# DeltaNet's triangular inverse in a hybrid attention layer stack: block doubling with both directions packed into one square, in place of powers and Newton steps

## Chip, cores and metric

The kernel runs on one core of a Trainium2 chip. The metric is the device time of one execution in microseconds (us), median of the runs. TensorE (PE) multiplies, VectorE (DVE), ScalarE (ACT) and GpSimd (POOL) do the rest, and SyncE (SP) issues the loads of weights. Each engine runs its own list of instructions in order and waits on semaphores that the others count up.

## The reference

Two layers over 128 context and 256 latent tokens, width 2048. Layer 0 is neighbourhood attention, layer 1 is gated DeltaNet with 16 key heads, 32 value heads of 128 and two directions. For each head, chunk and direction it solves a unit triangular system:

```python
decay = jnp.exp(jnp.where(incl, gc[..., :, None] - gc[..., None, :], -jnp.inf))
kb = k * beta[..., None]
a_mat = (jnp.where(strict, jnp.einsum('bhnid,bhnjd->bhnij', kb, k) * decay, 0.0)
         + jnp.eye(DN_CHUNK, dtype=jnp.float32))
rhs = jnp.concatenate([v * beta[..., None], kb * jnp.exp(gc)[..., None]], axis=-1)
sol = lax.linalg.triangular_solve(a_mat, rhs, left_side=True, lower=True, unit_diagonal=True)
```

The backward direction is the same on the reversed sequence, so its matrix is upper triangular in the order of the tokens. The kernel uses chunks of 128 tokens, three of them (CHUNKS): one of context, two of latents. It forms the inverse of the 128x128 matrices itself, four per chunk and key head (two directions times two value heads, index u).

## The kernel before

**Stages.** After the attention layer (phases na, out0) come `ba` (gates), `dnP` (projection of the first key head), `dn0` (a loop of 8 turns), `outA`, `dn1` (7 turns), `dnE` (the last head, with nothing beside it) and `outB`. A turn of dn0 or dn1 does the DeltaNet chain of one key head and, spread between the steps of that chain, the projection of the next head: 96 parts (12 halves of weights of 8 parts), each of three matmuls of 384 columns (`multiply`, L445 to L447), for float32 is split into a high and a low piece.

**The list.** `merge` deals the 96 parts out over the chain: before an entry with `seen` weight so far stand int(seen * 96 / (total + 2)) parts. The result, DN_PLAN, is walked by PE, ACT, DVE and POOL alike (the four functions `dn`), each taking what is its own from an entry. So the order of an entry's work on an engine is the order in the list.

**What a part brings to the other engines.** At the first part of each half ACT makes w_hi of the half three ahead (`split_hi`, L405), then, at some halves, evicts a projected tile into `padded`; DVE then makes w_lo = raw - w_hi (`split_lo`, L413), which waits for w_hi. From half 4 on, at every second part of the first ten of each sixteen, DVE does one of five taps of the short convolution (L1262, L1264).

**The chain.** In order: `norms` (sums of squares of q and k on PE; logarithm and exponential on ACT), `decay`, `broad`, `unit` (DVE), `gram` for each chunk (on PE k times k, k times q and the turned k; on DVE the masked gram L1278, then four products `c` L1285 and the masked decay L1292), `values`, the inversion, `recall`, `apply`, `state`, `out`, `squares`, `out_norm`.

**The inversion before** (INVERT; PE in `invert`, L766 and L774). Stage for stage, and in each for chunks 0, 1, 2: `ct` turns c; POOL takes the diagonal blocks of 16 (`near`, L1490) and DVE those of the turned one (L1338) and adds the identity (L1339); p2, p4, p8 and their turned ones are powers, x1 to x3 multiply them up to the inverse of the blocks; `xt0` turns it; three Newton steps t, xn, xt extend it to the whole; `res` (float32) and `xf` correct it. Each product is a group of four 128x128 matmuls into one bank of 512 columns, `res` eight. The bank is evicted by ACT (L934) or DVE (L1343, L1347, L1351). Four banks are used in turn (`ring`), and a product waits until the reader of the product four before it is done (`ring_free`).

Of the kernel before, what the change touches and what calls it, by code (L numbers as in the profile page):

```python
# [31 lines left out]
P = 128  # L32
# [30 lines left out]
CONSTS = ["ident", "ones", "lt", "gt", "le", "ge", "near", "grid"]  # L63


def shape_constants():

    m, i = np.arange(P)[:, None], np.arange(P)[None, :]
    grid = np.zeros((P, P), np.float32)
    col, key = np.arange(P)[:, None] % GRID_W, np.arange(GRID_W)[None, :]  # L70
    first = np.clip(col - WIN_C // 2, 0, GRID_W - WIN_C)
    grid[:, :GRID_W] = np.where((key >= first) & (key < first + WIN_C), 0.0, MASKED)
    tables = {"ident": m == i, "ones": m >= 0, "le": m <= i, "ge": m >= i, "gt": m > i, "lt": m < i,
              "near": m // 16 == i // 16, "grid": grid}
    return np.concatenate([np.broadcast_to(tables[n], (P, P)).astype(np.float32) for n in CONSTS], axis=1)

# [77 lines left out]
READ_BY_SCALAR = {"p2", "p2t", "p4", "p4t", "p8t", "xt0"} | {f"x{a}{n}" for a in "nt" for n in range(1, NEWTON + 1)}  # L154

# [5 lines left out]
for _stage in range(len(INVERT) - 1):  # L161
    _chain += [(3 if _stage < 2 and c < 2 - _stage else 2 if _stage < 2 else 1, ("invert", _stage, c)) for c in range(CHUNKS)]
# [5 lines left out]
def merge(chain, parts):  # L168
# [3 lines left out]
    for weight, item in chain:  # L172
# [17 lines left out]
INVERT_OPERANDS = {"p2": ("e", "d"), "p2t": ("d", "e"), "p4": ("g", "f"), "p4t": ("f", "g"), "x1": ("g", "x"),  # L190
                   "p8t": ("d", "e"), "x2": ("e", "x"), "x3": ("f", "x"), "t": ("mtr", "x"), "xn": ("g", "d"),
                   "xt": ("d", "g"), "xf": ("g", "d")}
INVERT_NEEDS = {"ct": [("dve", "c")], "p2": [("pool", "near"), ("dve", "near")], "p2t": [],
                "p4": [("act", "p2t_")], "p4t": [], "x1": [("pool", "x0")],
                "p8t": [("act", "p4t_")], "x2": [("dve", "x1_")], "x3": [("act", "p8t_"), ("dve", "x2_")],
                "xt0": [("dve", "x3_")], "res": [("act", f"xt{NEWTON}_")], "xf": [("dve", "res_")]}
for _n in range(1, NEWTON + 1):
    INVERT_NEEDS |= {f"t{_n}": [("act", f"xt{_n - 1}_"), ("act", "mtr")], f"xn{_n}": [("dve", f"t{_n}_")],
                     f"xt{_n}": []}


def dn_products():

    made = []
    for item in DN_CHAIN:
# [11 lines left out]
        elif what == "invert":  # L217
            made += [(f"{p}_{item[2]}", "act" if p in READ_BY_SCALAR else "dve") for p in INVERT[arg]]
# [12 lines left out]
assert len(PRODUCTS) % RING == 0  # L231
# [4 lines left out]
def emit(nc, known, dram):  # L236
# [4 lines left out]
    with ExitStack() as ctx:  # L241
# [23 lines left out]
        twice = sb("twice", [P, P])  # L265
# [88 lines left out]
        conv = region.take("conv", [P, 4, CONV_OUT])  # L354
        g_mask = [inv["c", c] for c in range(CHUNKS)]
# [6 lines left out]
                                 "halves_done", "evacuated", "small_in", "x_in", "x_out", "bias_in", "k_out",  # L362
# [195 lines left out]
        def _(pe):  # L558
# [197 lines left out]
            def invert(pe, turn, stage, c):  # L756
                g = {n: inv[n, c] for n in ("c", "mt", "mtr", "d", "e", "f", "g", "x")}
                def out_of(name):
                    wait_steps(pe, turn, ring_free(f"{name}_{c}"), *[(e, f"{n}{c}") for e, n in INVERT_NEEDS[name]])
                    return ring(f"{name}_{c}")  # L760

                def four(name, lhs, rhs, wide=False):
                    bank = out_of(name)
# [12 lines left out]

                for name in INVERT[stage]:
                    if name in ("ct", "xt0"):
                        turned(name, "c" if name == "ct" else "x")
                    elif name == "res":  # L780
                        four(name, "mt", "x", wide=True)
                    else:
                        kind = name if name in INVERT_OPERANDS else name.rstrip("0123456789")
                        four(name, *INVERT_OPERANDS[kind])

# [6 lines left out]
        def _(act):  # L792
# [131 lines left out]
            def dn(act, phase, turn):  # L924
# [11 lines left out]
                for item in DN_PLANS[phase]:  # L936
# [51 lines left out]
                    elif what == "invert":  # L988
                        c = item[2]
                        for name in INVERT[arg]:  # L990
                            if name in READ_BY_SCALAR:
                                slot = {"p2": "f", "p2t": "g", "p4": "d", "p4t": "e", "p8t": "f"}.get(
                                    name, "g" if name.startswith("xt") else "x")
                                others = []
                                if name == "xt0":
                                    others = [("dve", f"x1_{c}")]
                                elif name == "p4":
                                    others = [("pool", f"x0{c}")]
                                elif name.startswith("xn"):

                                    others = [("pe", f"xt{name[2:]}_{c}")]
                                copy(f"{name}_{c}", inv[slot, c][:].rearrange("p u i -> p (u i)"),
                                     ring(f"{name}_{c}")[:], *others)
                        if arg == 1:
                            wait_steps(act, turn, ("dve", f"ct_{c}"), ("pool", f"near{c}"))
                            done("act", f"mtr{c}", nc.scalar.activation(inv["mtr", c][:], inv["mt", c][:], ACT.Copy))
# [601 lines left out]
```

How the kernel before makes its waits and increments, by code:

```python
        def raw_wait(eng, phase, turn, k):  # L383
            n, _, per, _, _, _ = pos[phase]
            eng.wait_ge(raw_full[(n + k) % RAW_SLOTS], 16 * ((n + k) // RAW_SLOTS + 1) + turn * (16 * per // RAW_SLOTS))
            return (n + k) % RAW_SLOTS
# [10 lines left out]
        def split_hi(act, phase, turn, k):  # L398
            raw_n, mk = split_place(phase, turn, k)
            _, _, per, split, _, _ = pos[phase]
            act.wait_ge(raw_full[raw_n % RAW_SLOTS], 16 * (raw_n // RAW_SLOTS + 1) + turn * (16 * per // RAW_SLOTS))
            if mk >= SPLIT_SLOTS:
                act.wait_ge(s["halves_done"], mk - SPLIT_SLOTS + 1 + turn * split)
            nc.scalar.activation(w_hi[:, mk % SPLIT_SLOTS, :], raw[:, raw_n % RAW_SLOTS, :], ACT.Copy)\
                .then_inc(s["hi_ready"], 1)
# [1 line left out]
        def split_lo(dve, phase, turn, k):  # L408
            raw_n, mk = split_place(phase, turn, k)
            split = pos[phase][3]
            dve.wait_ge(s["hi_ready"], mk + 1 + turn * split)
            nc.vector.tensor_tensor(w_lo[:, mk % SPLIT_SLOTS, :], raw[:, raw_n % RAW_SLOTS, :],
                                    w_hi[:, mk % SPLIT_SLOTS, :].bitcast(F32), ALU.subtract)\
                .then_inc(consumed[raw_n % RAW_SLOTS], 1)
# [1 line left out]
        def operands_ready(pe, phase, k, part):  # L417
# [6 lines left out]
            name = f"lo{kt}" if chunk == 1 else f"y_lo{kt}"  # L424
            if known is not None:
                pe.wait_ge(steps.sems["dve"], steps.base("dve", made) + known.order[made, "dve"].index(name) + 1)
```

## Time and profile before

| | before |
|---|---|
| median of 3 runs | 3038.81 us (3037.86 to 3039.78) |
| profiled execution, span | 3035.0 us |
| PE, DVE, ACT, POOL busy | 2776.8, 1887.6, 1375.1, 577.0 us |
| HBM read, written | 345.76, 15.73 MB |

The span runs from the first to the last instruction of one profiled execution; the runs were timed from outside. Times in views are us from the span's start unless marked ns. An interval in square brackets at the end of a row of instructions is the time in which the engine sat idle before it, with what ended that. "x4" is a count of instructions merged into one row; the start is that of the first. The granted clock is a share of full speed.

### The profile page before, as it was taken

Reading aid. Unit: us, or ns where it says so; the run is one execution under the profiler, and the core shown is the slowest. Engines: PE = TensorE matmul, PEld = TensorE weight load, DVE = VectorE, ACT = ScalarE, POOL = GpSimd, SP = SyncE. Lnnn points to the kernel's source line nnn. Section 1 sums busy time; section 2 is a strip of 40 time slices with the busy share of each in tenths; the row PEclk is TensorE's granted clock in tenths of the full one; section 3 lists DMA queues with packets and bytes.
Section 4 is the critical chain, followed back from the end, with each engine's and each line's share of the span. In section 5 each row is a group of like instructions: output and inputs, shape, how many; then the busy total and the mean of one; then the engine's idle time right before and its main releaser. Section 6 shows DMA issues by size and latency. Waiting matters only on the chain. (4 is left out here: it accounts for less than half of the span.)

```text
span 3035.0 us, 51975 instructions
## 1 busy us (share of the span) xinstructions
PE 2776.8 (91%) x17133; PEld 2680.1 (88%) x17133; DVE 1887.6 (62%) x3054; ACT 1375.1 (45%) x2263; POOL 577.0 (19%) x716
## 2 busy tenths in 40 slices
PE   2459999999998799999999999898999999998797
PEld 2458999999998789999999999898999999997797
DVE  3888888888843555666566656435556655665333
ACT  1033344334333545565556555324555655555422
POOL 3312222222111121122112211102211221122011
PEclk9999999999999799999999999999999999999799
DMA  8556666666643222112112222333211221121042
GB/s 239 189 198 223 232 229 229 227 233 231 220 146 117 104 81 70 65 66 69 63 65 68 69 67 66 132 124 111 74 58 66 69 69 62 62 73 45 4 165 91
DMA packets 115499, 362.09 MB, mean 119 GB/s; under 512 B 29056, under 2 KB 31232, under 8 KB 114560
## 3 DMA queue, kind: packets, MB, share of 16 engines
q1 hardware_dynamic: 69408, 252.74, 24.4%
q0 software_dynamic: 21200, 87.04, 8.6%
q10 hardware_dynamic: 24848, 21.76, 2.6%
q8 instruction: 24, 0.39, 0.1%
q14 instruction: 19, 0.16, 0.0%
HBM read 345.76 MB, written 15.73 MB: 119 GB/s over the span
## 5 line engine op out<-in xcount | busy, mean ns | idle before, releaser
L445 PE MATMUL bank<-h_hi,w_hi 128*128 128x384 f32 x2576 | 964.4, 374 | 49.0 <-DVE h_lo L1106 34.3
L447 PE MATMUL bank<-h_hi,w_lo 128*128 128x384 f32 x2576 | 872.8, 339 | 0.0
L446 PE MATMUL bank<-h_lo,w_hi 128*128 128x384 f32 x2576 | 870.1, 338 | 0.0
L413 DVE TENSOR_TENSOR w_lo<-raw,w_hi 128x1024 fp32r<-128x1024 f32 x418 | 542.3, 1299 | 436.1 <-ACT w_hi L405 399.6
L405 ACT ACTIVATE w_hi<-raw 128x1024 fp32r<-128x1024 f32 x418 | 442.1, 1060 | 457.2 <-PE bank L447 428.9
L445 PEld LDWEIGHTS bank<-h_hi,w_hi 128*128 128x128 f32 x2576 | 491.6, 191 | 72.2 <-issue 45.4
L446 PEld LDWEIGHTS bank<-h_lo,w_hi 128*128 128x128 f32 x2576 | 492.5, 191 | 13.5 <-issue 7.2
L447 PEld LDWEIGHTS bank<-h_hi,w_lo 128*128 128x128 f32 x2576 | 488.3, 190 | 0.0
L1071 DVE SCALAR_TENSOR_TENSOR ada_terms<-raw_ada,cond_rows 128x1024 f32<-128x1024 f32 x256 | 312.7, 1221 | 11.2 <-DMA raw_ada<-in_late 6.7
L445 PE MATMUL bank<-y_hi,w_hi 128*128 128x384 f32 x768 | 262.8, 342 | 29.2 <-DVE y_lo L1176 22.0
L446 PE MATMUL bank<-y_lo,w_hi 128*128 128x384 f32 x768 | 261.8, 341 | 0.0
L447 PE MATMUL bank<-y_hi,w_lo 128*128 128x384 f32 x768 | 261.7, 341 | 0.0
L1462 POOL TENSOR_TENSOR qk_sq<-conv 128x386 f32<-128x386 f32 x34 | 27.6, 831 | 942.4 <-PE bank L716 908.6
L571 PE MATMUL bank<-cond,raw 128*128 128x2 f32 x384 | 84.8, 354 | 107.1 <-DMA raw<-in_stream 56.5
L571 PEld LDWEIGHTS bank<-cond,raw 128*128 128x128 f32 x384 | 83.3, 331 | 108.5 <-DMA raw<-in_stream 57.9
L1264 DVE SCALAR_TENSOR_TENSOR conv<-padded,conv_w,conv 128x386 f32<-128x386 f32 x256 | 169.2, 661 | 13.1 <-DVE conv L1264 9.0
L445 PEld LDWEIGHTS bank<-y_hi,w_hi 128*128 128x128 f32 x768 | 147.6, 192 | 31.4 <-issue 23.2
L934 ACT ACTIVATE inv_g<-bank 128x512 fp32r<-128x512 f32 x240 | 143.2, 597 | 46.8 <-PE bank L774 41.5
L1071 DVE SCALAR_TENSOR_TENSOR ada_terms<-raw,cond_rows 128x1024 f32<-128x1024 f32 x80 | 125.3, 1567 | 53.3 <-ACT cond L831 32.5
L1347 DVE SCALAR_TENSOR_TENSOR inv_d<-bank,twice 128x512 fp32r<-128x512 f32 x144 | 96.0, 686 | 100.2 <-PE bank L766 100.2
L1410 POOL DMA_DIRECT2D raw_ada<-in_late x128 | 68.8, 538 | 448.8 <-DVE ada_terms L1071 357.6
L446 PEld LDWEIGHTS bank<-y_lo,w_hi 128*128 128x128 f32 x768 | 147.5, 192 | 0.0
(216 smaller groups left out, 4410.7 us busy)
## 6 DMA issues: line engine op xcount, KB each, us to landing
raw<-in_stream SPq DMA_DIRECT2D x482, 512.0 KB, 3.3
raw_ada<-in_late POOLq DMA_DIRECT2D x128, 512.0 KB, 3.7
x_kept<-y POOLq DMA_DIRECT2D x2, 3072.0 KB, 9.8
y<-x_kept POOLq DMA_DIRECT2D x2, 3072.0 KB, 10.2
bias<-in_rpb ACTq DMA_DIRECT2D x16, 256.0 KB, 6.2
S<-in_state ACTq DMA_DIRECT2D x16, 256.0 KB, 2.6
out_state_out<-s_out ACTq DMA_DIRECT2D x16, 256.0 KB, 2.1
y<-in_x ACTq DMA_DIRECT2D x1, 3072.0 KB, 21.0
```

The costliest lines, as they stand in the source:

```text
L405: nc.scalar.activation(w_hi[:, mk % SPLIT_SLOTS, :], raw[:, raw_n % RAW_SLOTS, :], ACT.Copy)\
L413: nc.vector.tensor_tensor(w_lo[:, mk % SPLIT_SLOTS, :], raw[:, raw_n % RAW_SLOTS, :], w_hi[:, mk % SPLIT_SLOTS, :].bitcast(F32), ALU.subtr ...
L445: nc.tensor.matmul(bank[:, 0:T], w_hi[:, slot, w], hi[:, kt, :], start=kt == 0, stop=False)
L446: nc.tensor.matmul(bank[:, 0:T], w_hi[:, slot, w], lo[:, kt, :], start=False, stop=False)
L447: last = nc.tensor.matmul(bank[:, 0:T], w_lo[:, slot, w], hi[:, kt, :], start=False, stop=kt == KT - 1)
L571: mm = nc.tensor.matmul(bank[:, 2 * tile:2 * tile + 2], weights[:, j * P:(j + 1) * P], cond[:, kt, :], start=kt == 0, stop=kt == KT - 1)
L934: done("act", name, nc.scalar.activation(dst, src, ACT.Copy))
L1071: i = nc.vector.scalar_tensor_tensor(ada_terms[:], weights, 1.0, cond_rows[:, g, half * HALF:(half + 1) * HALF], ALU.mult, ALU.mult, accum ...
L1264: i = nc.vector.scalar_tensor_tensor(dst, src, w, dst, ALU.mult, ALU.add)
L1347: done("dve", f"{name}_{c}", nc.vector.scalar_tensor_tensor(inv["d", c][:], src, -1.0, ident if name == "res" else two, ALU.mult, ALU.add))
L1410: pool.dma_start(raw_ada[:, k % 2, :], dram["late"][bass.ds(8 * turn + k, 1)].rearrange("a p f -> p (a f)"))\
L1462: done("pool", f"square{n}", nc.gpsimd.tensor_tensor(qk_sq[:, n, :], conv[:, n, :], conv[:, n, :], ALU.mult))
```

## The change

The four inverses of a chunk are formed by doubling: from blocks of two to blocks of 128 in six levels (LEVELS). The matrix of the forward direction has its content above the diagonal, that of the backward one below, so both directions of a value head fit into one square: `both` = c of direction 0 + c of direction 1, made by DVE. Each level has three products per chunk, each of two 128x128 matmuls (one per value head): `left` turns the present inverse, `cross` multiplies the packed square with it, and `off` multiplies that, masked by the level's pairs (DVE, with the constants `pairs`), with the present inverse's other side. ACT copies left, DVE evicts cross and (in two instructions) off; POOL copies the columns that stay (`kept`, two instructions) into the other of two buffers. Before the first level POOL adds the identity to c (`plus_one`) and makes the first blocks (`right`, two instructions). After the last `turned` turns all four, and `res` and `xf` correct as before. `near`, the powers, Newton steps, `twice` and `mtr` go. The masks `pairs` are fetched by POOL's DMA queue ahead of x, at the phase fetch0. The weights in the chain change with the stages. A cut of the diff (buffers, assertions and the removed bodies are left out):

```diff
-NEWTON = 3
-INVERT = [["ct"], ["p2", "p2t"], ["p4", "p4t", "x1"], ["p8t", "x2"], ["x3"], ["xt0"]]
-for _n in range(1, NEWTON + 1):
-    INVERT += [[f"t{_n}"], [f"xn{_n}", f"xt{_n}"]]
-INVERT += [["res"], ["xf"]]
+INVERT = [f"{step}{n}" for n in LEVELS for step in ("left", "cross", "off")] + ["turned", "res", "xf"]
+READ_BY_SCALAR = {"turned"} | {f"left{n}" for n in LEVELS}
...
-    _chain += [(3 if _stage < 2 and c < 2 - _stage else 2 if _stage < 2 else 1, ("invert", _stage, c)) for c in range(CHUNKS)]
+    _chain += [(2 if _stage == 0 else 1, ("invert", _stage, c)) for c in range(CHUNKS)]
...
+                if name == f"left{n}":
+                    if n == 1:
+                        wait_steps(pe, turn, ring_free(f"{name}_{c}"), ("pool", f"right{c}"))
+                    else:
+                        wait_steps(pe, turn, ring_free(f"{name}_{c}"), ("dve", f"off{n - 1}_{c}"), ("pool", f"kept{n - 1}_{c}"))
+                    for v in range(2):
+                        mm = nc.tensor.transpose(bank[:, v * P:(v + 1) * P], now[:, v, :].bitcast(F32), K["ident"])
+                elif name == f"cross{n}":
+                    wait_steps(pe, turn, ring_free(f"{name}_{c}"), ("act", f"left{n}_{c}"), ("dve", f"both{c}"))
+                    for v in range(2):
+                        mm = nc.tensor.matmul(bank[:, v * P:(v + 1) * P], g["both"][:, v, :], g["turn"][:, v, :],
+                                              start=True, stop=True)
+                elif name == f"off{n}":
+                    wait_steps(pe, turn, ring_free(f"{name}_{c}"), ("dve", f"cross{n}_{c}"))
+                    for v in range(2):
+                        mm = nc.tensor.matmul(bank[:, v * P:(v + 1) * P], g["cross"][:, v, :], now[:, 2 + v, :],
+                                              start=True, stop=True)
...
+                        done("dve", f"both{c}", nc.vector.tensor_tensor(
+                            inv["both", c][:], inv["c", c][:, 0:2, :], inv["c", c][:, 2:4, :], ALU.add))
...
+                if name == f"cross{n}":
+                    done("dve", f"{name}_{c}", nc.vector.tensor_tensor(
+                        inv["cross", c][:], bank[:, 0:2 * P].rearrange("p (v i) -> p v i", v=2),
+                        pairs[:, n - LEVELS[0], :].unsqueeze(1).broadcast_to([P, 2, P]), ALU.mult))
+                elif name == f"off{n}":
+                    now, after = inv[f"x{n % 2}", c], inv[f"x{(n + 1) % 2}", c]
+                    for turning in (1, 0):
+                        i = nc.vector.tensor_tensor(columns(after, 1 - turning, n, turning), columns(bank, 0, n, turning),
+                                                    columns(now, 1, n, turning).bitcast(F32), ALU.add)
+                    done("dve", f"{name}_{c}", i)
...
-                        done("pool", f"near{arg}", nc.gpsimd.tensor_tensor(inv["d", arg][:], inv["c", arg][:], near, ALU.mult))
+                        wait_steps(pool, turn, ("dve", f"both{arg}"), ("pool", "y1", True))
+                        done("pool", f"plus_one{arg}", nc.gpsimd.tensor_tensor(inv["c", arg][:], inv["c", arg][:], ident, ALU.add))
+                        wait_steps(pool, turn, ("pool", f"plus_one{arg}"))
+                        for right in range(2):
+                            side = inv["x1", arg][:, 2 * right:2 * right + 2, :].rearrange("p v (b t i) -> p (v b) t i", t=2, i=2)
+                            i = nc.gpsimd.tensor_tensor(side, starting(inv["c", arg], right), first, ALU.mult)
+                        done("pool", f"right{arg}", i)
...
+                    elif what == "invert" and INVERT[arg].startswith("left"):
+                        for turning in range(2):
+                            i = nc.gpsimd.tensor_copy(columns(after, turning, n, turning), columns(now, 0, n, turning).bitcast(F32))
+                        done("pool", f"kept{n}_{c}", i)
...
+                if phase == "fetch0":
+                    pool.dma_start(pairs[:], dram["pairs"]).then_inc(s["pairs_in"], 16)
```

## Rows read from the trace of the kernel before

**Rows 1.** Page, part 1: busy time and share of each engine.
```profile
PE 2776.8 (91%) x17133; PEld 2680.1 (88%) x17133; DVE 1887.6 (62%) x3054; ACT 1375.1 (45%) x2263; POOL 577.0 (19%) x716
```

**Rows 2.** Starts of beta_now, first instruction of a turn; then busy times in one turn.
```profile
L1232 DVE COPY beta_now<-ada_terms x2: 156/160/164, 1191.8 to 1294.4; 128x12 f32 x2
...
2372.40:2475.00 102.60, 101.07 (x679) 96.52 (x678) 63.04 (x109) 58.50 (x105) 21.36 (x24) 1.00 0.20 66
```

**Rows 3.** PE in order of time: start, length, line, operands, count; pitches of steps.
```profile
2261.76 0.38 PE L749 MATMUL bank<-decay,v_newB 128*128 128x128 f32 x2
...
2261.98 0.39 PE L752 MATMUL bank<-q_dec,S 128*128 128x128 f32 x2
...
2317.61 0.56 PE L766 MATMUL bank<-inv_x,inv_mtr 128*128 128x128 f32 x4
...
2318.58 0.56 PE L766 MATMUL bank<-inv_x,inv_mtr 128*128 128x128 f32 x4
...
2320.51 0.56 PE L766 MATMUL bank<-inv_d,inv_g 128*128 128x128 f32 x4
...
2321.93 0.56 PE L766 MATMUL bank<-inv_d,inv_g 128*128 128x128 f32 x4
```

**Rows 4.** All engines in order of time, start of the inversion in one turn.
```profile
2283.37 1.14 DVE L1285 SCALAR_TENSOR_TENSOR inv_c<-decay,beta_now,gram 128x128 f32<-128x128 f32 x4 [0.21 <-DVE gram L1278]
...
2284.70 1.67 POOL L1490 TENSOR_TENSOR inv_d<-inv_c,consts 128x512 fp32r<-128x512 f32 x1 [12.01 <-DVE inv_c L1285]
...
2285.16 2.30 DVE L413 TENSOR_TENSOR w_lo<-raw,w_hi 128x1024 fp32r<-128x1024 f32 x1
...
2294.03 4.75 POOL L1495 TENSOR_TENSOR inv_x<-consts,inv_d 128x512 fp32r<-128x512 f32 x3
...
2295.81 0.66 PE L766 MATMUL bank<-inv_d,inv_e 128*128 128x128 f32 x4 [0.80 <-DVE inv_e L1338]
...
2296.27 0.68 DVE L1338 TENSOR_TENSOR inv_e<-bank,consts 128x512 fp32r<-128x512 f32 x1
```

**Rows 5.** All engines in order of time, where a half of the weights is split.
```profile
2315.68 0.60 PE L774 MATMUL bank<-consts,inv_x 128*128 128x128 f32 x4
...
2316.40 0.60 ACT L934 ACTIVATE inv_g<-bank 128x512 fp32r<-128x512 f32 x1 [0.37 <-PE bank L774]
...
2316.89 1.05 ACT L405 ACTIVATE w_hi<-raw 128x1024 fp32r<-128x1024 f32 x1
...
2317.97 1.23 DVE L413 TENSOR_TENSOR w_lo<-raw,w_hi 128x1024 fp32r<-128x1024 f32 x1 [2.86 <-ACT w_hi L405]
...
2319.12 0.41 DVE L1262 TENSOR_SCALAR conv<-padded,conv_w 128x386 f32<-128x386 f32 x1
```

**Rows 6.** ACT and PE in order of time, end of a turn to the next gram.
```profile
2264.71 0.85 ACT L1023 ACTIVATE o_sq<-bank 128x384 f32<-128x384 f32 x2
...
2278.04 1.04 ACT L405 ACTIVATE w_hi<-raw 128x1024 fp32r<-128x1024 f32 x1
...
2281.62 0.38 PE L682 MATMUL bank<-dn_qk 128*128 128x128 f32 x2
```

**Rows 7.** Groups by line and shape: count, busy time, mean ns.
```profile
L946 ACT ACTIVATE padded<-bank 128x256 f32<-128x256 f32 x64 | 24.4, 381 | 0.0
...
L1138 DVE TENSOR_TENSOR bank<-bank,bias 128x256 f32<-128x256 f32 x32 | 13.6, 427 | 3.1 <-PE bank L599 3.1
```

**Rows 8.** PE gap at the start of out0, and the clock behind it.
```profile
853.76 0.69 PE L445 MATMUL bank<-y_hi,w_hi 128*128 128x384 f32 x1 [3.40 <-DVE w_lo L413]
...
854.00:856.00 2.00, 2.00 (x7) 0.50 0.56 160
```

**Rows 9.** Last turn (dnE): its inversion's end, and the clock there.
```profile
2848.48 1.16 PE L716 MATMUL bank<-dn_v,inv_c 128*128 128x128 f32 x8 [1.72 <-DVE inv_c L1351]
...
2848.00:2856.00 8.00, 6.29 (x32) 6.00 (x33) 2.68 (x9) 2.28 (x8) 0.00 (x0) 0.60 0.00 0
```

**Rows 10.** DMA answer of the stretch at out0: issue, size, us to landing.
```profile
y<-in_x POOLq DMA_DIRECT2D x1, 3072.0 KB, 10.4
```

More of the change, by code:

```diff
@@ L61, with pair_masks @@
 FILL = 8
-CONSTS = ["ident", "ones", "lt", "gt", "le", "ge", "near", "grid"]
+LEVELS = range(1, 7)
+CONSTS = ["ident", "ones", "lt", "gt", "le", "ge", "first", "first_again", "grid"]
+def pair_masks():
+    m, i = np.arange(P)[:, None, None], np.arange(P)[None, None, :]
+    n = np.arange(LEVELS[-1] + 1)[None, :, None]
+    return np.where((m >> (n + 1) == i >> (n + 1)) & (m >> n != i >> n), -1.0, 0.0).astype(np.float32)
 def shape_constants():
@@ L185 @@
             "dnE": DN_CHAIN}
[L190 to L199, printed above, removed]
 def dn_products():
@@ L354, in emit @@
         conv = region.take("conv", [P, 4, CONV_OUT])
+        pairs = region.take("pairs", [P, len(LEVELS), P])
         g_mask = [inv["c", c] for c in range(CHUNKS)]
@@ L756, in invert @@
             def invert(pe, turn, stage, c):
[L757 to L763, printed above, removed]
-                    for u in range(4):
-                        b = g[rhs][:, u, :]
-                        mm = nc.tensor.matmul(bank[:, u * P:(u + 1) * P], g[lhs][:, u, :], b.bitcast(F32) if wide else b,
+                g = {n: inv[n, c] for n in ("c", "d", "x0", "x1", "turn", "cross", "both", "turned")}
@@ L777, in invert @@
[L777 to L784, printed above, removed]
+                        mm = nc.tensor.matmul(bank[:, u * P:(u + 1) * P], g["d"][:, u, :], g["x1"][:, u, :],
+                                              start=True, stop=True)
@@ L987, in dn @@
                              ("dve", "recallB", True), ("pe", "apply0", True))
[L988 to L1006, printed above, removed]
+                    elif what == "invert" and INVERT[arg] in READ_BY_SCALAR:
+                        c, name = item[2], INVERT[arg]
+                        wide = inv["turned" if name == "turned" else "turn", c]
+                        copy(f"{name}_{c}", wide[:].rearrange("p u i -> p (u i)"),
+                             ring(f"{name}_{c}")[:, 0:P * (4 if name == "turned" else 2)])
                     elif what == "apply":
@@ L1324, in invert @@
             def invert(dve, turn, stage, c):
-                wide = [P, 4, P]
-                ident = K["ident"].unsqueeze(1).broadcast_to(wide)
-                near = K["near"].unsqueeze(1).broadcast_to(wide)
-                two = twice[:].unsqueeze(1).broadcast_to(wide)
-                def psum(name):
-                    added = {"x2": [("dve", f"x1_{c}")], "x3": [("dve", f"x2_{c}")]}.get(name, [])
-                    wait_steps(dve, turn, ("pe", f"{name}_{c}"), *added, *([("pool", "y1", True)] if name == "ct" else []))
-                    return ring(f"{name}_{c}")[:].rearrange("p (u i) -> p u i", u=4)
```

108 lines of the change are left out of this document (64 added, 44 removed).

## The prediction

> **What bounds the kernel now.** I read the page's busy times first [rows 1]: TensorE (PE) is busy 91% of the span, DVE 62%, ACT 45%. Then I asked for the starts of the first instruction of a DeltaNet turn and for the busy times of one whole turn [rows 2]: the turns stand 102.6 us apart, and in one of them PE is busy for 101.07. So fifteen of the sixteen turns run at PE's pace with 1.5 us of waits, while DVE (63) and ACT (58) have room on average. PE, ACT, DVE and POOL each walk the same list (DN_PLAN) in order, so a late entry on one engine holds all that stands behind it there. The reader should therefore look at the list, not at averages. Third I read PE in order of time [rows 3]. A step of one part and one group of four 128x128 matmuls takes 0.97 us, one of a part and two groups 1.42. So a group of four is worth 0.45 and a part 0.52. Two lone sets of two follow each other by 0.22; next to a part I take 0.25 for a set of two. Fourth, I read where the inversion begins and where a half of the weights is split [rows 4, 5], for these show what the other engines need per step.
>
> **What the change takes off PE.** Per chunk it replaces 20 groups of four and `res` by 18 sets of two, two groups of four and `res`. `res` is the same eight matmuls in both. 18 x (0.45 - 0.25) x 3 chunks = 10.8 us a turn. With 0.22 or 0.28 for a set of two it is 12.4 or 9.2. ACT's copies get fewer and half as wide, so ACT loses work. DVE keeps its total within about 3 us a turn: ten evictions of 512 columns per chunk become 6 of 256 columns, 12 short ones, `both`, and two of 512. POOL gets 36 small copies (`kept`), each due a whole level later, so I cost them at nothing; about 6 us of PE's work hide each. If nothing else changed, the turn would be 92.
>
> **What comes in its place: three waits, found by walking the new list.** With the new weights the parts fall differently: I counted entries with merge's own formula (96 parts over a weight of 108.5 instead of 93.5).
>
> *1. The start of the inversion.* Before, POOL's `near` was due at the second stage. Now the first product, `left1`, waits on DVE `c`, DVE `both`, POOL `plus_one` and two POOL products `right`. The rows show that POOL and a DVE instruction with two SBUF operands exclude each other: while POOL multiplies (2284.70, 1.67), w_lo takes 2.30 and ends 1.09 after POOL, against 1.23 alone; an eviction from PSUM beside POOL's next work takes its usual 0.68 [rows 4, 5]. The Trainium skill says the same for the shared port pair ("SBUF — State Buffer", Who interferes with whom), as a lock held for the whole instruction; by it `kept` would hold w_lo too, for which the sum has nothing, so by that rule the turn is longer still. Now the walk, from gram_0 on PE as 0. `c` runs from 1.75 to 2.9 [rows 4, 6], `both` (0.4) to 3.4, the mask (0.65, what lies between `c` and w_lo) to 4.0. `plus_one` is as large as `near`, some 1.15 once the port is free: 5.1. Then `right` (two halves of that width, 0.6 each) and the next chunk's `c` (1.14) share the port until 7.4; PE gets left1_0 near 7.0. Chunk 1: `both` 7.9, mask 8.5, `plus_one` 9.65, w_lo (1.07, the second half's split stands here in the list) 10.7, `right` 12.0, `c` of chunk 2 13.1. Chunk 2: 13.5, 14.2, 15.3, and `right` at 16.6. PE would reach left1_2 after 11 parts (5.7) and 25 matmuls of 0.11 (2.8), at 8.6. It waits 8.0 there; before, it waited about 1.0 at this place (0.80 of it in the row at 2295.81). Net +7.0. Without the port's lock and w_lo's queueing it would be 4.4 late, net +3.4; with `right` at twice its price, because its operands are read in pairs of columns, 3.7 more.
>
> *2. Each level.* Nine products and 8.0 parts make a level, so the start of a half of the weights falls at the same place in each: just after left_2 and before cross_0. ACT copies left_2, then splits w_hi; DVE splits w_lo, takes a tap, and only then evicts cross_0, on which off_0 waits. From left_2's start on PE: 0.52 to the copy (0.72 for four matmuls in rows 5, two less), 0.27 to w_hi (copy of 0.38 [rows 7] less the overlap that rows 5 show), 1.08 to w_lo, 1.15 to the tap, 0.4, and 0.43 for cross_0 [rows 7]: 3.9. PE comes there after left_2, cross_0 to cross_2 (1.0) and three parts (1.56): 2.56. It waits 1.35 per level, six levels, 8.1 a turn. The old list had the same order on ACT and DVE (w_lo waits 2.86 for w_hi in rows 5), but there the product behind it was due after longer steps, and PE didn't wait.
>
> *3. The end of a turn.* Between `out` and the next gram_0 (2261.76 to 2281.62, 19.86) ACT works without a break from o_sq to w_hi [rows 3, 6]: norms, table loads, exponentials. The new list has 17 parts there instead of 20, 1.56 less cover; silu moves ahead of o_sq (0.8 sooner) and a decay ahead of w_hi (0.6 later). Net I take +1.2 (0.7 to 1.6). One part less between recall_B and apply_B, which wait on DVE: +0.5 (0 to 0.5).
>
> *4. The clock.* A PE gap of 3.40 was followed by a granted clock of 0.50, the lower level (1.2 GHz) [rows 8]. The gaps at left1_1 and left1_2 are 3.7 and 3.3 in my walk. Part of the slow stretch lies under the w_lo wait: +1.2 (0 to 4).
>
> Sum per turn: -10.8 + 7.0 + 8.1 + 1.2 + 0.5 + 1.2 = +7.2, times 15 = +108.
>
> **Once each.** The last turn (dnE) has no parts to hide anything; its inversion ends in apply at 2848.48 [rows 9]. It loses the 10.8 of PE work and takes on wait 1: -4 (from -20, if PE's work is done at half clock as before, to +7). The masks `pairs` (0.39 MB) are fetched by POOL ahead of x, at whose landing out0 already waits 3.40 [rows 8]: an eighth of a transfer of 10.4 [rows 10], +1.3. `twice` and the wait for `pairs` cost nothing: the first is a single instruction at the start, the second is met long before it is asked. Sum: +108 - 4 + 1 = +105. The profiled span of 3035.0 is 3.8 below the median of the runs, 3038.81; I leave that distance as it is: 3143.
>
> **The rivals.**
>
> A, the forecast: the three waits stand, 3143, own range 3085 to 3230. For it: the order on each engine is in the code, and each duration has a row.
>
> B, faster: PE stays the bound and all evictions are hidden, as in the old turns. 15 x -10.8 - 4 + 1 gives 2874. For it: PE waits only 1.5 of 102.6 before, and DVE and ACT are idle for 40 us in each turn. It decides where `right` is there by 8.6 and cross_0 by 2.56 after left_2. Against: a start at 1.75, three times `c`, `both` and mask (2.2) and one w_lo make 9.4 on DVE alone.
>
> C: wait 1 is only the 4.4 without the port, and no clock dip: 7.2 - 3.6 - 1.2 = +2.4 a turn, 3072.
>
> D: wait 1 stands, but w_hi and w_lo come early enough in each level: 7.2 - 8.1 = -0.9, 3022. It decides at 1.35 us of lead; the old row with 2.86 of waiting speaks against.
>
> E: the gaps of 1.35 in every level keep PE at 1.2 GHz through the inversion: a level's 6.4 us of PE work becomes 12.8, less what the waits already hide, some +4 a level, 24 a turn: 3500. For it: in dnE the clock reads 0.60 around a gap of only 1.72 [rows 9]. Against: the turns of before show gaps of 0.80 and PE at full speed. The Trainium skill tells of such swings from short gaps between groups of matmuls ("TensorE: Matmul & The Clock Gate", A second HAM failure mode: psum-queue depth-cycling); by that rule the time is E's.
>
> **How the numbers follow.** A 0.55, B 0.12, C 0.18, D 0.10, E 0.05. The likeliest is A, 3143. The range leaves out B and E (0.17): from D, 3010 with its spread, to A with `right` at twice its price (+56) and a longer slow clock (+42), 3250. Faster by over 0.2% (6 us, about what a measurement of this kernel can tell from no change) are B and most of D: 0.20; within it the rest of D and a little of C: 0.04; slower 0.76.
>
> **What would show it.** PE waiting for POOL's `right` at left1_1 and left1_2, 3 to 5 us each, in every turn; PE waiting for DVE's cross at off_0 about 1.3 us, six times a turn, with w_lo waiting for w_hi ahead of it; PE's busy time near 90 of a turn near 110; a granted clock under 1.0 after left1. It is wrong if turns fall to 92 to 98, if POOL's `right` ends before PE comes, or if PE's waits lie elsewhere.

## The result and the profile after

The changed kernel takes 3105.85 us (median; 3103.76 to 3107.59) against 3038.34 of the kernel before: ratio 1.0226, 95% interval 1.0212 to 1.0241. The forecast was 3143 with a range of 3010 to 3250. The profiled execution has a span of 3105.6, before 3035.0: +70.6.

Where these 70.6 us lie is read from the first instruction of each turn (`beta_now`). The first turn starts 3.3 later than before (1088.3 against 1085.0). The eight turns of the first group, with the projection behind them, take 1017.0 instead of 976.6 (+40.5, 5.1 a turn), the seven of the second 756.9 instead of 724.1 (+32.8, 4.7 a turn), and from the start of dnE to the end it is 243.4 instead of 249.3 (-5.9). So fifteen turns lose 4.9 us each, and dnE gains.

The page's busy times, which answer [rows 1]; then the starts of `beta_now` around one turn, and the busy times in that turn (PE, PEld, DVE, ACT, POOL, then granted clock, DMA share and GB/s), which answer [rows 2]:

```profile
PE 2652.8 (85%) x15405; PEld 2517.3 (81%) x15405; DVE 1875.3 (60%) x3581; ACT 1169.4 (38%) x1975; POOL 750.8 (24%) x1341
```
```profile
L1237 DVE COPY beta_now<-ada_terms x2: 166/167/168, 1309.0 to 1415.9; 128x12 f32 x2
```
```profile
1309.00:1415.90 106.90, 93.01 (x570) 85.86 (x570) 62.06 (x141) 45.48 (x87) 32.30 (x63) 0.95 0.18 64
```

PE has 8 us less to do in this turn (93.01 for 101.07), with 109 matmul records fewer, and the turn is 4.3 longer. It now stands still for 13.9 us of it instead of 1.5, and the clock was not at its upper level throughout. What PE waited for, over the whole span (total, times, longest), and the same waits in this one turn, in order of time (the wait stands in brackets):

```profile
PE bank L777 <- POOL inv_x L1499: 106.1, 48, 4.0
PE bank L786 <- DVE inv_cross L1338: 88.6, 75, 1.3
...
PE bank L692 <- DVE dn_qk L1276: 19.6, 13, 1.5
...
PE bank L726 <- DVE recallB L1308: 5.5, 16, 1.2
```
```profile
1317.06 0.49 PE L692 MATMUL bank<-dn_qk 128*128 128x128 f32 x2 [1.51 <-DVE dn_qk L1276]
1324.01 0.44 PE L777 MATMUL bank<-consts,inv_x 128*128 128x128 f32 x2 [0.67 <-POOL inv_x L1499]
1328.98 0.69 PE L777 MATMUL bank<-consts,inv_x 128*128 128x128 f32 x2 [3.49 <-POOL inv_x L1499]
1333.63 0.69 PE L777 MATMUL bank<-consts,inv_x 128*128 128x128 f32 x2 [2.04 <-POOL inv_x L1499]
1345.35 0.44 PE L786 MATMUL bank<-inv_x,inv_cross 128*128 128x128 f32 x2 [1.10 <-DVE inv_cross L1338]
1353.11 0.44 PE L786 MATMUL bank<-inv_x,inv_cross 128*128 128x128 f32 x2 [1.31 <-DVE inv_cross L1338]
...
```

L692 is gram_0, L777 `left`, L786 `off`. L777 waits for POOL's `right` (L1499) 48 times: once per chunk and turn, dnE too. L786 waits for DVE's `cross` 75 times: five of the six levels in each of fifteen turns. The start of the inversion on POOL and DVE in the same turn:

```profile
1320.80 1.57 POOL L1495 TENSOR_TENSOR inv_c<-inv_c,consts 128x512 f32<-128x512 f32 x1 [12.98 <-DVE inv_both L1296]
...
1322.13 2.23 DVE L1290 SCALAR_TENSOR_TENSOR inv_c<-decay,beta_now,gram 128x128 f32<-128x128 f32 x4 [0.19 <-PE bank L700]
...
1325.34 2.29 DVE L406 TENSOR_TENSOR w_lo<-raw,w_hi 128x1024 fp32r<-128x1024 f32 x1
...
1326.62 2.31 POOL L1499 TENSOR_TENSOR inv_x<-inv_c,consts 128x256 fp32r<-128x256 f32 x2
...
1330.40 1.65 POOL L1495 TENSOR_TENSOR inv_c<-inv_c,consts 128x512 f32<-128x512 f32 x1 [1.47 <-DVE inv_both L1296]
1332.13 1.45 POOL L1499 TENSOR_TENSOR inv_x<-inv_c,consts 128x256 fp32r<-128x256 f32 x2
```

DVE's `c` of chunk 1 takes 2.23 beside POOL's `right`, w_lo 2.29 beside POOL's addition, and POOL's `right` 2.31 beside w_lo: the two hold each other up, as in [rows 4]. The second level, from its last `left` on PE to the eviction that `off` waits for:

```profile
1341.62 0.38 PE L777 MATMUL bank<-consts,inv_x 128*128 128x128 f32 x2
...
1342.32 1.05 ACT L398 ACTIVATE w_hi<-raw 128x1024 fp32r<-128x1024 f32 x1
...
1343.41 1.23 DVE L406 TENSOR_TENSOR w_lo<-raw,w_hi 128x1024 fp32r<-128x1024 f32 x1 [3.18 <-ACT w_hi L398]
1344.55 0.42 DVE L1267 TENSOR_SCALAR conv<-padded,conv_w 128x386 f32<-128x386 f32 x1
1344.88 1.08 DVE L1338 TENSOR_TENSOR inv_cross<-bank,pairs 128x256 fp32r<-128x256 f32 x3
```

DVE idles 3.18 us for w_hi, and only behind w_lo and the tap does it come to the crosses that PE finished earlier. Last, the granted clock of three stretches of the turn:

```profile
1309.00:1329.00 20.00, 14.32 (x81) 12.14 (x80) 13.82 (x24) 9.77 (x20) 7.03 (x6) 0.95 0.17 57
1329.00:1337.20 8.20, 6.16 (x22) 5.66 (x23) 3.37 (x8) 2.30 (x5) 6.72 (x6) 0.50 0.15 56
1337.20:1415.90 78.70, 72.53 (x470) 68.07 (x470) 44.87 (x111) 33.41 (x63) 18.56 (x52) 1.00 0.19 67
```

Behind the 3.49 us gap PE runs 8.2 us at 0.50, the lower level of 1.2 GHz. The gaps of 1.1 to 1.3 in the levels leave it at 1.00. The whole low stretch is 10.2 us long, in this turn and in each of the other fourteen, but its place alternates. Here and in the next turn:

```profile
1327.10:1337.30 10.20, 6.28 (x23) 5.77 (x23) 5.16 (x10) 3.04 (x7) 8.65 (x9) 0.50 0.15 51
1436.30:1446.50 10.20, 7.92 (x30) 7.42 (x29) 4.52 (x11) 1.92 (x5) 8.00 (x11) 0.50 0.22 76
```

In this turn it begins 1.9 us before the gap ends (left1_1 at 1328.98) and so covers 6.28 us of PE's work; in the next it begins 0.3 us behind the gap (left1_1 at 1436.02) and covers 7.92. After the first turn of each group, turns of about 106.9 and 108.0 us alternate for this reason.

### The profile page after: what moved, and what is told of

Read it like the earlier page. It is cut to its first block and busy times, and to the rows that moved or that the text cites. A ratio compares the mean times of both kernels' runs of the same rounds, so it can differ in the third digit from the quotient of the medians.

```text
span 3105.6 us, 50344 instructions
## 1 busy us (share of the span) xinstructions
PE 2652.8 (85%) x15405; PEld 2517.3 (81%) x15405; DVE 1875.3 (60%) x3581; ACT 1169.4 (38%) x1975; POOL 750.8 (24%) x1341
## 5 line engine op out<-in xcount | busy, mean ns | idle before, releaser
L438 PE MATMUL bank<-h_hi,w_hi 128*128 128x384 f32 x2576 | 1000.0, 388 | 47.9 <-DVE h_lo L1110 33.2
L406 DVE TENSOR_TENSOR w_lo<-raw,w_hi 128x1024 fp32r<-128x1024 f32 x418 | 529.7, 1269 | 632.4 <-ACT w_hi L398 591.8
L440 PE MATMUL bank<-h_hi,w_lo 128*128 128x384 f32 x2576 | 885.5, 344 | 0.0
L439 PE MATMUL bank<-h_lo,w_hi 128*128 128x384 f32 x2576 | 883.9, 343 | 0.0
L1075 DVE SCALAR_TENSOR_TENSOR ada_terms<-raw_ada,cond_rows 128x1024 f32<-128x1024 f32 x256 | 312.7, 1222 | 13.9 <-DMA raw_ada<-in_late 9.5
L1516 POOL CAST inv_x<-inv_x 128x128 fp32r<-128x128 f32 x576 | 181.7, 349 | 378.1 <-DVE inv_x L1344 360.9
L953 ACT ACTIVATE inv_turn<-bank 128x256 fp32r<-128x256 f32 x288 | 110.3, 386 | 426.0 <-PE bank L777 424.4
L777 PE MATMUL bank<-consts,inv_x 128*128 128x128 f32 x576 | 120.5, 297 | 106.1 <-POOL inv_x L1499 106.1
L786 PEld LDWEIGHTS bank<-inv_x,inv_cross 128*128 128x128 f32 x576 | 104.1, 201 | 112.6 <-DVE inv_cross L1338 112.6
L777 PEld LDWEIGHTS bank<-consts,inv_x 128*128 128x128 f32 x576 | 79.0, 148 | 133.8 <-POOL inv_x L1499 112.1
L786 PE MATMUL bank<-inv_x,inv_cross 128*128 128x128 f32 x576 | 108.3, 275 | 88.6 <-DVE inv_cross L1338 88.6
```

What stands on the lines that cost most here:

```text
L406: nc.vector.tensor_tensor(w_lo[:, mk % SPLIT_SLOTS, :], raw[:, raw_n % RAW_SLOTS, :], w_hi[:, mk % SPLIT_SLOTS, :].bitcast(F32), ALU.subtr ...
L438: nc.tensor.matmul(bank[:, 0:T], w_hi[:, slot, w], hi[:, kt, :], start=kt == 0, stop=False)
L439: nc.tensor.matmul(bank[:, 0:T], w_hi[:, slot, w], lo[:, kt, :], start=False, stop=False)
L440: last = nc.tensor.matmul(bank[:, 0:T], w_lo[:, slot, w], hi[:, kt, :], start=False, stop=kt == KT - 1)
L777: mm = nc.tensor.transpose(bank[:, v * P:(v + 1) * P], now[:, v, :].bitcast(F32), K["ident"])
L786: mm = nc.tensor.matmul(bank[:, v * P:(v + 1) * P], g["cross"][:, v, :], now[:, 2 + v, :], start=True, stop=True)
```

## The experiments

The theory: the lost time consists of two waits that the order of the list makes (`right` too late at left1, the split ahead of cross_0 in each level), a small one at gram_0, and the half clock that follows the first. Its main rival: the doubling gives DVE and POOL too much work for the time that PE leaves them, and the waits would return wherever the list puts that work. All ratios are to the kernel before, timed beside each. The diffs are shortened to the lines that matter.

**The split moved by five parts (e1).** In the loops of ACT and DVE over the list (ACT's eviction into `padded` stays at the first part):

```diff
-if what == "part" and item[2] == 0:
+if what == "part" and item[2] == 5:
     split_hi(act, phase, turn, arg + LOOKAHEAD)      # and split_lo on DVE
```

> Changed kernel, but ScalarE and VectorE take the split of the next weight half (w_hi, w_lo) at the sixth part of each half instead of the first, so that it no longer stands just before the first cross of a level. Theory (the level waits come from where the split stands in the list): the 5.9 us per turn on the level products and about 1.2 us on gram_0 go, the 6.6 us per turn at left1 stay; turn 100 to 101.5 us, time 2995 to 3015 us. Rival (VectorE has too much work between two levels, wherever the split stands): the waits come back at another product, turn 106 to 108 us, time 3095 to 3115 us.

Measured: 3009.75 us, ratio 0.9901 (0.9885 to 0.9918). What PE waited for, and the busy times of one turn:

```profile
PE bank L778 <- POOL inv_x L1501: 116.9, 48, 4.0
PE bank L727 <- DVE recallB L1310: 19.9, 16, 1.3
```
```profile
1398.63:1499.20 100.57, 92.28 (x573) 86.78 (x572) 63.24 (x141) 45.77 (x88) 37.15 (x63) 0.95 0.20 68
```

The 88.6 us at `off` and the 19.6 at gram_0 have no row left among PE's waits, and the same work of DVE (63.24 in this turn, 62.06 before the move) finds room. 14 us came back at recall_B, ahead of which a split now stands, and 11 at left1. So the level waits were a matter of place, and the rival fell. This one line also brings the changed kernel 1.0% under the kernel before; what the same line does there is told under e6.

**The old rule for the weights (e2).**

```diff
-_chain += [(2 if _stage == 0 else 1, ("invert", _stage, c)) ...
+_chain += [(3 if _stage < 2 and c < 2 - _stage else 2 if _stage < 2 else 1, ("invert", _stage, c)) ...
```

> Changed kernel, but the entries of the inversion in the list have the weights that the rule of the kernel before would give them (3, 3, 2 in the first stage; 3, 2, 2 in the second; 1 after), so that the parts and with them the splits fall elsewhere. Theory (the waits are a matter of the list's phase): the level waits fall from 5.9 to 1 to 2 us per turn, the waits at left1 from 6.6 to about 5, turn 101 to 103 us, time 3005 to 3035 us. Rival (the inversion by doubling is short of VectorE or GpSimd time, whatever the order): within 15 us of the changed kernel, 3090 to 3120 us.

Measured: 3013.96, ratio 0.9918 (0.9902 to 0.9935). No wait at `off` is left; `right` 96.0 us (6.0 a turn, where about 5 was expected), gram_0 26.6, and a new one of 12.2 at `left` for DVE's `off`. With these weights a level has 7.5 parts instead of 8.0, so the splits drift through the levels and no longer meet cross_0. It is a second way to nearly the same time as e1: the change in the weights, a side line of the diff, cost 92 us, more than the 68 that the changed kernel lies behind.

**Without the identity (e3), and the identity on DVE (e5).** e3 drops POOL's addition of the identity to `c`; e5 moves it:

```diff
+# dve, behind both{c}
+done("dve", f"plus_one{c}", nc.vector.tensor_tensor(inv["c", c][:], inv["c", c][:], ident, ALU.add))
-# pool, ahead of right{c}
-done("pool", f"plus_one{arg}", nc.gpsimd.tensor_tensor(inv["c", arg][:], inv["c", arg][:], ident, ALU.add))
```

> Changed kernel without GpSimd's addition of the identity to c, three of 1.25 to 1.64 us per turn: it leaves out that part of the computation. Theory (the start of the inversion waits for GpSimd's chain of addition and first squares): the chain is 3.9 us shorter by the third chunk, the wait at left1 falls from 6.6 to 2.5 to 3.5 us per turn, and the half clock that follows it shortens too; turn 102 to 104 us, time 3030 to 3065 us. Rival (VectorE's c, one each 2 us, sets the start, and GpSimd only follows): 3095 to 3110 us.

> Changed kernel with the addition of the identity to c moved from GpSimd to VectorE, right behind the sum of both directions. Theory (GpSimd's chain is what is late at left1): GpSimd has 3.9 us less up to the third chunk, VectorE some 0.6 us more per chunk; the wait at left1 falls from 6.6 to 3 to 4.5 us per turn, time 3045 to 3080 us, less gain than without the addition. Rival (VectorE is what is late there): its c come 0.6 and 1.2 us later and the wait grows, 3110 to 3130 us.

Measured: 3056.4 (1.0061, 1.0044 to 1.0077) without it, 3084.82 (1.0149, 1.0132 to 1.0166) on DVE. PE's waits at left1, first without the identity, then with it on DVE, and there in one turn POOL's `right` of the second chunk, DVE's `gram` of the third, ACT's copy that frees a bank, and PE at the second chunk's product:

```profile
PE bank L777 <- ACT k_nat L1000: 39.8, 15, 2.7
PE bank L777 <- POOL inv_x L1497: 27.7, 18, 2.9
```
```profile
PE bank L777 <- ACT k_nat L1000: 58.6, 15, 3.9
PE bank L777 <- POOL inv_x L1500: 37.8, 18, 3.6
```
```profile
1322.53 2.81 POOL L1500 TENSOR_TENSOR inv_x<-inv_c,consts 128x256 fp32r<-128x256 f32 x2 [2.20 <-DVE inv_c L1299]
...
1324.66 0.68 DVE L1283 TENSOR_TENSOR gram<-bank,consts 128x512 f32<-128x512 f32 x1
...
1325.37 0.28 ACT L1000 ACTIVATE k_nat<-bank 128x128 f32<-128x128 f32 x1 [3.94 <-DVE gram L1283]
...
1325.78 0.43 PE L777 MATMUL bank<-consts,inv_x 128*128 128x128 f32 x2 [3.91 <-ACT k_nat L1000]
```

POOL's addition is on the path: without it the time is 49 us shorter. Moved to DVE, it gave 21 where I had expected 26 to 61. The wait at left1, both releasers together, fell from 6.6 to 4.2 and 6.0 a turn (totals by 16), where I had expected 2.5 to 3.5 and 3 to 4.5. A second chain stands close behind POOL's: PE needs a bank that ACT empties (`k_nat`), and ACT does so after DVE's `gram` of the third chunk, which with the move has one more operation per chunk ahead of it. In the changed kernel this copy ends at 1328.54, only 0.4 us ahead of the second chunk's `right` (1328.93):

```profile
1328.26 0.28 ACT L1000 ACTIVATE k_nat<-bank 128x128 f32<-128x128 f32 x1 [4.63 <-DVE gram L1283]
```

In the rows of e5 `right` is there at 1325.34 and `k_nat` ends at 1325.65: what POOL gains, DVE loses again. So the rival held in part here; neither engine alone is what is late at the start.

**The kept columns copied twice (e4c).** Each of POOL's 36 copies per turn (`kept`) is made a second time:

```diff
+for again in ("first", "kept"):
+    if again == "kept": wait_steps(pool, turn, ("pool", f"first{n}_{c}")); lone()
     for turning in range(2):
         i = nc.gpsimd.tensor_copy(columns(after, turning, n, turning), columns(now, 0, n, turning).bitcast(F32))
-    done("pool", f"kept{n}_{c}", i)
+    done("pool", f"{again}{n}_{c}", i)
```

> Changed kernel in which GpSimd copies the kept half of each level twice (36 more copies of 0.35 us per turn, 11.4 us more of GpSimd's time in a turn in which it is busy for 32 of 107). Theory (those copies are due a level later and cost nothing on the path): turn longer by 0 to 0.7 us, time 3100 to 3116 us. Rival (GpSimd's copies are late, or hold the port that VectorE's work in SBUF needs, and so delay cross and off): turn longer by 3 us or more, 3150 us or more.

Measured: 3104.81 (1.0221, 1.0204 to 1.0238), the time of the changed kernel. The group of these copies, and two turns:

```profile
L1520 POOL CAST inv_x<-inv_x 128x128 fp32r<-128x128 f32 x1152 | 365.6, 356 | 221.8 <-DVE inv_x L1344 173.5 <-POOL inv_x L1520 48.3
```
```profile
1305.72:1413.31 107.59, 93.63 (x570) 86.49 (x569) 62.06 (x142) 45.41 (x87) 43.51 (x99) 0.95 0.18 64
1413.31:1520.30 106.99, 92.94 (x571) 85.79 (x570) 62.11 (x141) 45.64 (x87) 44.38 (x99) 0.95 0.18 64
```

POOL is busy for 44 of 107 us instead of 32, and the turns keep their length. So as much again of `kept` costs nothing at this place in the list. It doesn't keep clear of w_lo, though. Both in the changed kernel, in the same turn as above:

```profile
1335.72 1.41 DVE L406 TENSOR_TENSOR w_lo<-raw,w_hi 128x1024 fp32r<-128x1024 f32 x1 [4.80 <-ACT w_hi L398]
1335.99 1.30 POOL L1516 CAST inv_x<-inv_x 128x128 fp32r<-128x128 f32 x1
```

The copy takes 1.30 beside w_lo, 0.29 in the median of all; w_lo takes 1.41 beside q_dec and this copy, 1.23 alone. What is held up here is mostly the copy, and it is due a level later.

**Cover for the start (b1, b2).** Both have larger weights in the first stage and keep the splits near the last `off` of a level, where e1 has them (in the list at `left_0` of the next level, in level 1 at `cross1_1`); b2 also has the identity on DVE, as e5.

```diff
-(2 if _stage == 0 else 1, ("invert", _stage, c))
+((4, 6, 5)[c] if _stage == 0 else 1, ("invert", _stage, c))
+SPLIT_AT = [5, 1, 5, 7, 3, 2, 1, 0, 0, 5, 0, 0]
-if what == "part" and item[2] == 0:
+if what == "part" and item[2] == SPLIT_AT[arg]:
     split_hi(act, phase, turn, arg + LOOKAHEAD)      # and split_lo on DVE
```

> Changed kernel with two edits of order alone: the entries of the first stage of the inversion weigh 4, 6 and 5 instead of 2 each, so that some nine more parts of projection (0.48 us of TensorE each at full clock) stand between gram_0 and the third left1; and each split of a weight half is taken, in the levels, right behind the last off of a level. Theory (both waits are gaps of order, and the half clock follows them): left1 waits 0 to 2 us per turn instead of 7.3 in the run with the split moved alone, the turn falls from 100.6 to 93 to 96 us, time 2895 to 2940 us, faster than both kernels. Rival (GpSimd's pace at the start, one chunk in 4 to 5 us, holds whatever stands before it): turn 97.5 us or more, 2960 to 3005 us.

> The kernel with nine more parts of cover and the splits behind the offs, and in addition the identity added to c on VectorE instead of GpSimd. If left1 still waits for GpSimd under that cover, this is 10 to 40 us faster than the cover alone; if the cover already hides GpSimd's chain, the two are within 10 us of each other, 2895 to 2940 us; if VectorE's c set the start, it is 5 to 20 us slower.

Measured: 2938.18 (0.9665, 0.9649 to 0.9681) and 2923.49 (0.9626, 0.961 to 0.9642). PE's wait at left1 in each, and one turn of b2:

```profile
PE bank L778 <- POOL inv_x L1501: 70.2, 46, 4.0
```
```profile
PE bank L778 <- POOL inv_x L1502: 60.5, 33, 3.6
```
```profile
1381.60:1476.30 94.70, 89.46 (x569) 83.39 (x568) 63.03 (x145) 44.49 (x87) 30.24 (x60) 1.00 0.20 72
```

The new order takes 72 us off e1. The waits fall by 47 us at left1 and by 19 at recall_B, ahead of which no split stands any more; some 26 come up at other products, and PE's busy time of a turn falls from 92.28 to some 89.8 where the clock stays at its upper level. At left1 3.9 us of wait per turn are left (70.2 less some 11 in dnE), where I had expected 2 at most: POOL's pace per chunk still shows, so the rival holds in part. With the cover, the identity on DVE is worth 15 us, near the lower end of what was expected. The row of b2 gives PE's work in a turn at full clock: 89.46 us.

This turn of b2 holds a gap of 2.48 us and keeps its clock, which the turn before it, with a gap of 2.47, did not. The product behind the gap in each, and the clock behind it:

```profile
1307.09 0.69 PE L778 MATMUL bank<-consts,inv_x 128*128 128x128 f32 x2 [2.47 <-POOL inv_x L1502]
...
1403.29 0.44 PE L778 MATMUL bank<-consts,inv_x 128*128 128x128 f32 x2 [2.48 <-POOL inv_x L1502]
```
```profile
1306.90:1310.20 3.30, 3.11 (x12) 3.11 (x13) 0.42 (x1) 1.33 (x2) 3.30 (x7) 0.50 0.48 159
1403.30:1407.00 3.70, 3.70 (x26) 3.70 (x27) 2.20 (x4) 1.89 (x4) 3.70 (x4) 1.00 0.37 142
```

Each of the fifteen turns of b1 and of b2 has one gap of 2.45 to 2.65 there. The clock fell at 4 of them in b1 and at 6 in b2, for some 3.4 us each; at the other twenty it stayed at 1.00. So the length of a gap alone doesn't tell whether the clock falls.

**More cover, and what it ran into (b3, b4).** b3 weighs the first stage 4, 7, 7, shifts the splits with it, and lets the third half's w_lo wait for the last `right`. b4 is b3 with one split taken later, behind off1_0 (from b3 to b4):

```diff
-SPLIT_AT = [5, 1, 5, 6, 4, 3, 2, 1, 0, 0, 0, 0]
+SPLIT_AT = {..., (2, 5): 2, (4, 2): 3, (4, 5): 4, ...}      # (half, part): the half whose split is taken there
```

> The kernel with cover, splits behind the offs and the identity added on VectorE, with three further edits of order: the first stage weighs 4, 7 and 7, the splits follow the offs of the new list, and the split taken in the third half waits for the last first squares on GpSimd, so that its w_lo doesn't run beside them. Theory (the 3.4 us per turn still lost at left1 are short cover and a w_lo that shares the port with the third chunk's squares, 2.81 us there against 1.74 to 1.84 for the others): left1 waits 0 to 1.5 us per turn, the turn falls from 95.4 to 92.5 to 94.5 us, time 2875 to 2910 us. Rival (thinner cover in the levels gives it back: cross and off wait again): 2915 to 2945 us.

> The kernel of the run before, except that the split that was taken in the fourth half is taken at the third part of the fifth, behind the first off of level 1. In that run one wait was left in each turn, 2.19 us at the first off of level 1, behind two w_lo of 4.41 us together next to 3.50 us of GpSimd's q_dec. Theory (it is this place, one w_lo too many ahead of the first cross): the wait falls to 0 to 0.5 us, the half clock behind it goes, the turn falls from 95.6 to 92.5 to 94 us, time 2880 to 2905 us. Rival (thinner cover in all levels): 2915 to 2930 us, with waits at other products instead.

Measured: b3 2930.11 (0.9646, 0.9625 to 0.9667), no better than b2 and in its rival's range; b4 2910.36 (0.957, 0.9552 to 0.9587). DVE, POOL and PE in a turn of b3, in order of time, and then a turn of b4:

```profile
1302.13 3.50 POOL L1511 TENSOR_TENSOR q_dec<-q_dec,dn_qk 128x512 f32<-128x512 f32 x2
...
1302.30 4.41 DVE L407 TENSOR_TENSOR w_lo<-raw,w_hi 128x1024 fp32r<-128x1024 f32 x2 [1.45 <-POOL inv_x L1504]
...
1307.10 0.44 PE L787 MATMUL bank<-inv_x,inv_cross 128*128 128x128 f32 x2 [2.19 <-DVE inv_cross L1345]
```
```profile
1282.20:1376.47 94.27, 89.72 (x570) 83.48 (x569) 63.47 (x144) 44.84 (x87) 32.33 (x60) 1.00 0.22 73
```

In b3 I had moved w_lo out of the way of `right` and into the way of `q_dec`: two w_lo took 4.41 instead of 2.5, and PE waited 2.19 for the cross behind them in each turn. In b4 that wait is 0.35 and no gap of a turn is above 1 us; the clock stays at 1.00. It gave 20 us, a little less than expected (2880 to 2905), since gaps of 0.9 and 0.6 came up at the next two products. b4 is 6.3% under the changed kernel and 4.3% under the kernel before as it stood.

**The same edit on the kernel before (e6).** The edit of e1, in the kernel before.

> The kernel before (not the changed one) with the split of each weight half taken at the sixth part instead of the first, the same edit that took 96 us from the changed kernel. Theory (the kernel before has TensorE busy for 101 of its 102.6 us per turn, so that order can give it 1.5 us per turn at most): between 3015 and 3055 us. Rival (the edit is a gain of its own, whatever the inversion): 2960 us or less.

Measured: 3015.3 (0.9922, 0.9901 to 0.9942). One turn:

```profile
1394.46:1495.53 101.07, 100.34 (x679) 96.77 (x678) 62.68 (x110) 58.06 (x105) 22.91 (x25) 1.00 0.20 67
```

The kernel before has its 1.5 us per turn to gain from order, and no more: PE is busy for 100.34 of 101.07. The doubling, in its best order tried, stands at 94.3. This also gives the fair comparison: with the one line of e1 in both, the changed kernel is at 0.9901 and the kernel before at 0.9922 (3009.75 and 3015.3 us), and the intervals overlap, so with this line alone no gain of the doubling is shown. With cover and the identity on DVE it does: b4 is 3.5% under e6.

## Why the forecast held, step by step

The sign and the mechanisms were right, and the time lies within the range, 37 us under the forecast. By the time alone rival C (3072, 34 below the measured time) is as near as the forecast (37 above it); the rows decide between them. The terms per turn, for the turn from 1309.0 to 1415.9:

- *PE's work, forecast -10.8 (9.2 to 12.4).* At full clock a turn's work is 89.46 in b2 and was 101.07 before [rows 2]: -11.6. That 18 sets of two instead of 18 groups of four per chunk are worth 0.2 us each holds. (Other turns at full clock read 89.5 to 90.0 in b1, b2 and b4, and 100.3 for the work of the kernel before in e6, so the size is known to about 1 us.)
- *The start, forecast +7.0.* The walk gave left1_0, left1_1 and left1_2 at 7.0, 12.0 and 16.6 us after gram_0; the rows give 6.95, 11.92 and 16.57. That is the part of the document most worth imitating: `c`, `both`, addition, w_lo and `right` were put on two engines that exclude each other, with durations of the old rows, and the three products came out within 0.1. The steps between are up to 0.35 off (the third chunk's mask ends at 13.9 and not 14.2, its `right` takes 1.45 and not 1.3), and these errors cancel in part. The wait at them is 6.2, not 8.0, since PE arrives later: its own work up to left1_2 takes 10.4 and not 8.6. The half clock makes 1.1 of that (left1_1 and its two parts take 2.62 from 1328.98 on, left1_0 and its two 1.48 from 1324.01 on); the other 0.6 is PE's work at full clock, 9.2 where the walk had 8.6. Less the 0.8 of old: +5.4. The waits at left1_2, 2.0 to 2.4, also lie below the 3 to 5 that were named as a sign. Over all turns it is 6.3 (106.1 less the 11.2 of dnE, by 15).
- *The levels, forecast 1.35 x 6 = +8.1.* From the last `left` to `off`, 3.85 was worked out and 3.73 is measured (1341.62 to 1345.35); PE would be there after 2.56, measured 2.63. The wait is 1.18 on average, in five levels: +5.9. Level 1 has none: cross_0 is ready 3.9 after the last `left` there too, but PE, in the slow stretch up to 1337.3, needs 4.24 (1333.63 to 1337.87) instead of 2.6, so the slow clock hides a wait of about 1.2. The other five are 0.17 shorter on average than worked out; in this level 0.12 of it stems from DVE's side and 0.07 from PE's.
- *The end of a turn, forecast +1.2 at gram_0 and +0.5 at recall_B.* 19.6 / 15 = 1.3, and 0.34. The 0.5 at o_sq that the old turn had is gone.
- *The clock, forecast +1.2 (0 to 4).* PE is busy for 93.01 in the turn, for 89.46 in b2 at 1.00: +3.5. (Half of the 6.28 in the low stretch, 3.1, says the same within the uncertainty of PE's work.) The gap that starts it was seen. The forecast gave no length for the slow stretch; its 1.2 was meant net of what lies under the w_lo wait, and net of the 1.1 at left1 and the 1.2 at level 1 about 1 is left. So this term held, and what the start and the levels lack beyond these 2.3 was mis-sized in its own right: some 0.5 at the start and 1.0 in the levels.

Sum: -11.6 + 5.4 + 5.9 + 1.3 + 0.3 - 0.5 + 3.5 = +4.3, which is the measured lengthening of this turn (106.9 against 102.6); every other turn is about 1 us longer, since the slow stretch begins later there, 4.9 in the mean. Forecast was +7.2. The 2.3 between, times 15, is 35 of the 37 us.

- *Once each.* dnE -5.9 (forecast -4, from -20 to +7). It has the full wait for `right` without cover, as said. The first turn starts 3.3 later, forecast 1.3 for `pairs`; all of it is there behind the wait at out0, which ends at 857.07 instead of 853.76 [rows 8]. DVE's w_lo, on which PE waits there, waits itself for x, whose transfer is issued 1.1 later (0.6 of that stems from before it) and takes 12.6 to landing instead of 10.4 [rows 10]. How much of this is the price of `pairs` is not shown: the nine other runs that fetch `pairs` start their first turn anywhere between 1083.6 and 1088.7.

The rivals. B (2874, PE bound) is not what the change does; but most turns of b1 (95.5 to 95.8, by order alone) and those of b4 (94.3, with the identity on DVE) show that most of the way there was a matter of order, as its condition ("where `right` is there by 8.6 and cross_0 by 2.56") said. C leaves out what the port adds to wait 1, and the slow clock; left1_1 and left1_2 came at the 12.0 and 16.6 of the walk with the port, and the clock fell. D leaves out the level waits; they were there. E (3500) would have needed the gaps of 1.1 to 1.3 in each level to bring the clock down: it reads 1.00 over 78.7 us that hold five of them. So the rule of the Trainium skill that stood behind E ("TensorE: Matmul & The Clock Gate", A second HAM failure mode: psum-queue depth-cycling) didn't come about at gaps of this size; at gaps of 3.49 here and of 2.19 in b3 the clock did fall. The rule of the Trainium skill on the shared port ("SBUF — State Buffer", Who interferes with whom) agrees at `right` and `q_dec`; it agrees at `kept` too, where it is the copy that is held up, but that `kept` would lengthen the turn by it is not borne out, as e4c shows.

## What to carry to other kernels

Where several engines walk one list in order, a change to the list's weights moves everything that is placed by counting: before giving up a change that takes work off the bound engine, look at which periodic job (here the split of the weights) has come to stand just ahead of a product that is waited for, and move that job. A gap on PE costs twice when the clock falls behind it, and the two costs overlap, as a slow PE comes later to its next wait; size them together. When one chain is shortened, look at once for the next (here ACT's copy behind DVE's `gram`), for it may be only a little earlier.

## What the runs showed of the hardware

- Two w_lo that take 1.23 each alone took 4.41 together beside two POOL products of 3.50 in all (1.28 each where DVE leaves the port alone): both engines lengthen each other, not only DVE. One by one they read 1.28 (POOL), 2.20 (w_lo), 2.26 (POOL), 2.29 (w_lo), and from the second on each ends 1.1 after the one before it: they alternate by whole instructions.
- PE's gaps and the clock, in otherwise dense work: at the 75 gaps of 1.1 to 1.3 us of the changed kernel, one every 7.6 us in the levels, it stayed at 1.00. At the fifteen of 3.49 it fell to 0.50, for 10.2 us each, in some turns within the gap and in others just behind it. In between the length of a gap doesn't decide: at gaps of 2.19 in b3 it fell in 14 of 15 turns, at gaps of 2.45 to 2.65 in b1 and b2 in 10 of 30, for 3.4 us each. What else decides is not shown.
